# The last channel piece's high parts written over those of the piece ahead, tile by tile

### What is the reference?

```python
h = rms_norm(x, norm_mix_w[i])
qa, ka, va, z, xbc, dt_raw, qs, ks_, vs, gate_logits = split_cols(h @ w_in[i])
...
def ssd_mixer(z, xbc, dt_raw, conv_w, conv_b, dt_bias, a_log, d_skip, norm_w):
    xbc = jax.nn.silu(causal_depthwise_conv(xbc, conv_w, conv_b))
    xs, bm, cm = jnp.split(xbc, [SSD_INNER, SSD_INNER + SSD_GROUPS * SSD_STATE], axis=-1)
    ...
    y = ssd_chunked_scan(xs, dt, a, bm, cm) + d_skip.astype(jnp.float32)[:, None] * xs.astype(jnp.float32)
```

### What does the change do?

The last piece's high parts go to 48 KB, over those of the piece ahead: the first column tile's half once xs2 has been computed, the second half, in parts of 256 and 768 elements per partition, once xs6 has been. ScalarE and VectorE take these splits behind the convolution of xs2 and around that of xs6. The 8 KB at 40 KB become a buffer for weights when xs5 has been computed; before, the 8 KB at 48 KB became one when xs6 had been.

```diff
-    put(xs[2], ("silu", 6), ("x_turn", 3), first=[("split", x_p[3])])
-    put(xs[6], ("silu", 7), ("y_products", 1), ("x_turn", 4))
+    then(("tile", xs[2]), ("drain", xs[2]), ("conv", xs[2]), ("split_tile", (x_p[3], 0)), ("silu", 6), ("x_turn", 3),
+         ("tile", xs[6]), ("drain", xs[6]), ("split_tile", (x_p[3], 1)), ("conv", xs[6]), ("split_tile", (x_p[3], 2)),
+         ("silu", 7), ("y_products", 1), ("x_turn", 4))
...
-SPLIT = [0, 1] + [k for what, k in STEPS if what == "split"]
+LAST_XS = TILES[tile_of("xs", 7)][2][0]
+SPLIT = [0, 1] + [k for what, k in STEPS if what == "split"] + [LAST_XS]
...
-... "split": LAST_STEP[SPLIT[-2]], ...
+... "split": LAST_STEP[SPLIT[-3]], ...
...
-          (48, "split", None), ((40, 136), "first_tile", None), ((44, 140), "window", None), (64, "window0", None), (72, "window1", None),
+          (40, "split", None), ((48, 136), "first_tile", None), ((52, 140), "window", None), (64, "window0", None), (72, "window1", None),
...
+        def tile_part(part):
+            return slice(*((0, HALF), (HALF, HALF + 2 * P), (HALF + 2 * P, PIECE))[part])
...
+                elif kind == "split_tile":            # ScalarE
+                    n, part = k
+                    s, _, count = SLOTS[n]
+                    a.wait_ge(*tile_done(tile_of("xs", 6 if part else 2)))
+                    a.wait_ge(weights_in[s], 16 * count)
+                    cols = tile_part(part)
+                    a.activation(w_hi[HI_SLOTS[n][0]][:, cols], raw[s][:, cols], ACT.Copy).then_inc(weights_hi, 1)
...
+                elif kind == "split_tile":            # VectorE
+                    n, part = k
+                    s, cols = SLOTS[n][0], tile_part(part)
+                    v.wait_ge(weights_hi, 2 * SPLIT.index(n) + part + 1)
+                    v.tensor_tensor(w_lo[s][:, cols], raw[s][:, cols], w_hi[HI_SLOTS[n][0]][:, cols].bitcast(F32),
+                                    ALU.subtract).then_inc(lo_vec, 1)
...
-                if k0 == 0:
-                    hi_ready(n, j)
-                    lo_ready(n, j)
+                if k0 == 0 or (n, j, k0) == (LAST_XS, 1, 2):
+                    hi_ready(n, j + k0 // 2)
+                    lo_ready(n, j + k0 // 2)
```

More of the change, by code:

```diff
@@ L287 @@
 B_MADE = main_before(("tile", tile_of("xbc", 0))) + 1
-SPLIT = [0, 1] + [k for what, k in STEPS if what == "split"]
+LAST_XS = TILES[tile_of("xs", 7)][2][0]
+SPLIT = [0, 1] + [k for what, k in STEPS if what == "split"] + [LAST_XS]
 H_READ = [max(n for n, s in enumerate(MAIN) if s[0] == "x_part" and s[1][1] <= 2 * q < s[1][2]) for q in range(4)]
-LAST_XS = TILES[tile_of("xs", 7)][2][0]
 FIRST_READ = CLOSED[tile_of("xs", 3)]
-FREE_FROM = {"start": -1, "window": LAST_WINDOW, "first_tile": FIRST_READ, **{"window%d" % q: n for q, n in enumerate(H_READ)}, "split": LAST_STEP[SPLIT[-2]], "dt": main_before(("dt", 0)) - 1,
+FREE_FROM = {"start": -1, "window": LAST_WINDOW, "first_tile": FIRST_READ, **{"window%d" % q: n for q, n in enumerate(H_READ)}, "split": LAST_STEP[SPLIT[-3]], "dt": main_before(("dt", 0)) - 1,
              "scored": main_before(("sb_scores", 1)) - 1, "turned": main_before(("sb_turn", 1)) - 1,
@@ L321 @@
 SLOTS = buffers(RAW_AT, range(len(PIECES)))
-HI_SLOTS = buffers(HI_AT, SPLIT)
-assert HI_AT[HI_SLOTS[SPLIT[-2]][0]][0] == 48
-assert HI_AT[HI_SLOTS[LAST_XS][0]][0] == 40 and RAW_AT[SLOTS[LAST_XS][0]][0] == 136
+HI_SLOTS = buffers(HI_AT, SPLIT[:-1])
+HI_SLOTS[LAST_XS] = HI_SLOTS[SPLIT[-2]][0], SPLIT[-2], HI_SLOTS[SPLIT[-2]][2] + 1
+assert HI_AT[HI_SLOTS[SPLIT[-3]][0]][0] == 40
+assert HI_AT[HI_SLOTS[LAST_XS][0]][0] == 48 and RAW_AT[SLOTS[LAST_XS][0]][0] == 136
 NORM_HOME = len(PIECES) - 12
 assert all(SLOTS[n][0] != SLOTS[NORM_HOME][0] for n in range(NORM_HOME + 1, len(PIECES)))
-NORM_COUNT = 2 * len(SPLIT) + 1
+NORM_COUNT = 2 * len(SPLIT) + 2
 IN_TWO = [b for b, (a, _, _) in enumerate(RAW_AT) if isinstance(a, tuple)]
@@ L559, in _ @@
                          "bias": (swa_turned, 1), "window": (pe_done, LAST_WINDOW + 1), "first_tile": (pe_done, FIRST_READ + 1),
-                         **{"window%d" % q: (pe_done, n + 1) for q, n in enumerate(H_READ)}, "split": (pe_done, LAST_STEP[SPLIT[-2]] + 1), "gated": (pe_done, CLOSED[tile_of("gb")] + 1)}
+                         **{"window%d" % q: (pe_done, n + 1) for q, n in enumerate(H_READ)}, "split": (pe_done, LAST_STEP[SPLIT[-3]] + 1), "gated": (pe_done, CLOSED[tile_of("gb")] + 1)}
             def load_piece(n):
```

### What did one profiled run look like?

How to read it: one execution, slowest core, us unless ns; L and a number is a source line. 1 busy time by engine, 2 the same in 40 slices (tenths; PEclk the granted TensorE clock), 3 DMA queues, 4 the chain that set the end, 5 groups by cost and what they waited for, 6 DMA issues and landing times.

```text
span 269.2 us, 3755 instructions; the slowest of 8 cores (267.7 to 269.2 us)
## 1 busy us (share of the span) xinstructions
PE 261.6 (97%) x1503; PEld 161.2 (60%) x1503; DVE 125.7 (47%) x227; ACT 83.2 (31%) x130; POOL 11.8 (4%) x34
## 2 busy tenths in 40 slices
PE   8999999999999999999999999999999999999992
PEld 8888663855656857648667877744753333333461
DVE  1888715055515973646876776458331110101212
ACT  2658261333439474724242422121000020000101
POOL 2000270000000020000000000000000000000000
PEclk9999999999999999999999999999999999999997
DMA  6999999999989979999999937899999999999941
GB/s 146 295 341 325 341 332 330 290 320 344 332 304 324 321 257 324 323 310 340 342 342 349 337 147 202 312 302 327 330 347 352 343 347 347 344 345 341 313 175 39
DMA packets 14756, 82.00 MB, mean 305 GB/s; under 512 B 1642, under 2 KB 3474, under 8 KB 6036
## 3 DMA queue, kind: packets, MB, share of 16 engines
q1 hardware_dynamic: 14516, 81.57, 91.6%
q10 hardware_dynamic: 224, 0.20, 0.2%
HBM read 81.49 MB, written 0.27 MB: 304 GB/s over the span
## 4 chain that ended last, share of the span: by engine, by line
PE 64%; issue 29%; DVE 3%; ACT 1%; POOL 0%; POOLq 0%; ACTq 0%; DVEq 0%
PE pj L1278 29%; PE pj L1249 10%; PE pj L1345 4%; PE mx L1345 4%; PE mx L1296 3%; PE mx L1249 3%; PE mx L1486 2%; PE mx L1494 1%; PE pj L1289 1%; DVE w_lo L911 1%; DVE xsT L890 1%; PE mx L1419 1%; PE mx L1432 1%; PE mx L1445 1%; PE mx L1370 1%
## 5 line engine op out<-in xcount | busy, mean ns | idle before, releaser
L1278 PE MATMUL pj<-h_split,w_hi 128*128 128x512 f32 x224 | 70.7, 397 | 0.0
L1278 PEld LDWEIGHTS pj<-h_split,w_hi 128*128 128x128 f32 x224 | 40.9, 188 | 11.6 <-issue 3.6
L1278 PE MATMUL pj<-h_split,w_lo 128*128 128x512 f32 x112 | 43.8, 391 | 0.0
L1249 PE MATMUL pj<-raw,hown 128*64 128x512 f32 x128 | 29.6, 599 | 0.0
L911 DVE TENSOR_TENSOR w_lo<-raw,w_hi 128x1024 fp32r<-128x1024 f32 x18 | 21.2, 1221 | 16.3 <-ACT w_hi L728 16.3
L1249 PE MATMUL pj<-raw,h2T 128*64 128x512 f32 x128 | 28.4, 594 | 0.0
L890 DVE SCALAR_TENSOR_TENSOR xsT<-tok,cols,xsT 128x509 f32<-128x509 f32 (+2 forms) x30 | 22.5, 750 | 10.2 <-ACT xsT L714 9.5
L1278 PEld LDWEIGHTS pj<-h_split,w_lo 128*128 128x128 f32 x112 | 21.0, 188 | 4.6
L1249 PE MATMUL mx<-raw,fT 128*64 128x512 f32 x96 | 22.0, 596 | 0.0
L728 ACT ACTIVATE w_hi<-raw 128x1024 fp32r<-128x1024 f32 x18 | 18.0, 1050 | 6.4 <-DMA raw<-weights 6.4
L1249 PEld LDWEIGHTS pj<-raw,h2T 128*64 128x64 f32 x128 | 9.0, 137 | 17.0 <-issue 16.9
(11 more groups left out here) (250 smaller groups left out, 314.5 us busy)
## 6 DMA issues: line engine op xcount, KB each, us to landing
raw<-weights SPq DMA_DIRECT2D x72, 1024.0 KB, 16.0
raw<-weights SPq DMA_DIRECT2D x6, 512.0 KB, 9.8
xin<-x_window SPq DMA_DIRECT2D x8, 128.0 KB, 6.9
xin<-x_window SPq DMA_DIRECT2D x4, 256.0 KB, 9.8
trev<-rel_rows SPq DMA_DIRECT2D x2, 128.0 KB, 11.4
x_own<-x_own SPq DMA_DIRECT2D x2, 128.0 KB, 14.0
wdt<-w_dt SPq DMA_DIRECT2D x1, 128.0 KB, 16.0
out<-yout SPq DMA_DIRECT2D x1, 128.0 KB, 2.4
```

Source lines behind the costliest of these rows:

```text
L1249: m = pe.matmul(dst[OWN * h:OWN * h + OWN, first:first + cols.stop - cols.start], tokens(PIECES[n][5] + kk), w, start=opens and kk == 0, s ...
L1278: m = pe.matmul(dst, w[:, kk, :], h_rows(h, kk), start=kk == 0 and x == 0, stop=kk == KT - 1 and x == 2)
```

### How fast was the old version?

| what | before |
|---|---|
| median of the runs | 271.11 us |
| the profiled execution's own time | 270.94 us |
| its span on the slowest core (core 0) | 269.2 us |
| spans of the 8 cores | 267.7 to 269.2 us |
| TensorE matmul busy | 261.6 us (97%) |
| VectorE, ScalarE busy | 125.7 us (47%), 83.2 us (31%) |
| bytes moved by the core | 82.00 MB, mean 305 GB/s |
| GB/s in the slices 20 to 27 of 40 | 342 342 349 337 147 202 312 302 |
| end of tile xs5, xs2, xs6, xs3 on TensorE | about 147.7, 155.2, 161.1, 170.6 us |

### What did the forecast say?

TensorE was taken to bound the kernel from the change nearly to the end. The sum was +0.25 us, less perhaps 0.1 us for a slightly fuller stream, so 271.25 us, range 270.6 to 271.8.

### Faster or slower?

Change in run time: +0.29%.

| | before | after |
|---|---|---|
| median of the runs (8 each) | 271.08 us | 271.76 us |
| lowest and highest | 270.85 to 271.5 | 271.53 to 272.1 |
| ratio to before, 95% interval | | 1.0029 (1.0020 to 1.0038) |
| mean of the eight cores' spans in the profiled execution | 268.5 us | 269.1 us |
| the same mean over all executions with the spans on record (30 and 8) | 268.52 us | 269.23 us |

What follows compares the result with a forecast made beforehand.

Steps and rivals of the forecast that it cites:

- The transpose comes about 0.25 us later: At the transpose behind xs6's convolution and silu: xs6's drain starts some 0.25 us later, so the transpose comes about 0.25 us later.
- The 0.1 us that a fuller stream of weights was to give back: In the stream of weight loads: a slightly fuller stream takes perhaps 0.1 us off the added time.
- y_products up to 0.1 us later: Behind xs2's convolution: VectorE's first low part, 1.18 us, delays the scaling y_products waits for, costing up to 0.1 us.
- The 3 us won by the load turn into idleness: In the DMA stream: later loads keep their gates, so the 3 us won become idleness; little of 0.56 us returns.
- The rest of the kernel hides nothing: From the change nearly to the end: TensorE's matmuls fill every stretch, except one 0.56 us weight wait before the last product.

### Why was the prediction wrong?

The kernel became slower by 0.68 us (271.08 to 271.76, ratio 1.0029, interval 1.0020 to 1.0038). The prediction said 271.25 us and held a difference of under 0.2% to be likeliest. The measured time lies 0.04 us inside the upper end of its range, 271.8 us, but by luck: no term of the prediction is the cost that was found.

**The main cause.** The split of 256 elements of the last channel piece was put, on ScalarE, behind its first operation of the convolution of xs6, and on VectorE ahead of its three. VectorE had to wait for the rounded part and then subtract before it could go on with the convolution. That put 0.65 us more between the drain and VectorE's three operations (from 1.63 to 2.28 us), and silu and a transpose stand right behind them. At the transpose the weight load had been waiting 0.38 us and the matmuls not at all, so nothing was left there to hide a delay: the waits became 1.12 to 1.14 and 0.70 to 0.71 us, on every core. With ScalarE's rounding alone moved ahead of the convolution, the kernel took 270.96 us, as before; with the load put back alone and the splits left, it took 271.69 us, where the kernel before took 271.12 us beside both. With 512 elements in that place instead of 256, the wait of the matmuls grew from 0.71 to 1.17 us.

**"The transpose comes about 0.25 us later": this step failed.** It had the right place, the chain from the drain of xs6 through convolution and silu to the transpose, and it counted only that the drain starts late. The drain was late by 0.12 us: before, it started 0.43 us behind the start of the tile's last matmul (160.72 to 161.15 us), after, 0.55 us (160.58 to 161.13). Against that it was sized at 0.25 us. The 0.65 us of the small split has no term in the prediction, and no reason is given for leaving it out. It would have cost next to nothing if ScalarE rounded ahead of its convolution operation, as the kernel with that one edit shows. The code says otherwise: that operation is emitted in the step named "drain", ahead of the split, and the step named "conv" is VectorE's alone. With that order seen, the timeline of before would have given most of it. VectorE waited 0.94 us for ScalarE's operation; anything that had to start on ScalarE behind it and be finished on VectorE ahead of the three was added to that wait. The changed kernel shows 0.41 us on the chain for the rounding and 0.43 us for the subtraction of 256 elements, of which some 0.2 us overlap the ends of their neighbours. 0.12 and 0.65 make 0.77 us, and the distance of the two load issues around the transpose, one gated by TensorE's work ahead of it and one by its work behind it, grew by 0.73 to 0.78 us, core by core. The 0.1 us that a fuller stream of weights was to give back did not show.

**"y_products up to 0.1 us later": it came no later.** The products that use the transposed tiles were to wait for a scaling on VectorE, behind the split of 1024 elements. The weight loads of y_products start 0.32 us behind the start of the last matmul of xs6 both before (160.72 to 161.04) and after (160.58 to 160.90), on every core.

**"The 3 us won by the load turn into idleness": right, as far as the traces go.** The DMA engines moved 176 instead of 10 GB/s from 158 to 162 us on core 7, and 211 instead of 268 GB/s in the ten microseconds behind, where the next loads wait for TensorE. Of the wait for weights at the end, 0.56 us on the slowest core before, 0.41 us stood on the slowest core after; of the other cores one had 0.14 us before, and none after. With the rounding moved ahead of the convolution, the kernel with the earlier load took 270.96 us and without it 271.12 us, which the intervals do not tell apart; averaged over the cores the spans were 268.53 and 268.55 us.

**The rest of the kernel hides nothing.** From the transpose of y to the first of the last sums, TensorE takes 77.9 us on core 1 both before (185.38 to 263.31) and after (186.78 to 264.71), and 77.9 to 78.1 us on all the others but core 0 before and core 7 after, which wait for weights. Ahead of the transpose of y it is idle for 0.37 to 0.38 us on every core before and after, so that wait for VectorE took up none of the delay either. What is lost at 166 us is still lost at the end, less only what a wait for weights gives back. That step of the prediction held.

**The order within an engine decided whether the work cost anything, its size how much.** After the change VectorE stood idle for 1.25 us until the small rounded part came, at 163.07 us, although the operation behind it had all its inputs at 162.73 us, when ScalarE's convolution operation ended. The Trainium skill, in "TensorE: Matmul & The Clock Gate", section "Architectural detail: the array is 16× 32×32, not 1× 128×128", states that ScalarE and VectorE are strict in-order queues. The trace agrees, by the 0.34 us for which VectorE stood idle with that operation ready. The three subtractions of 1024, 768 and 256 elements took 1215, 955 and 426 ns. The Trainium skill, in "VectorE: DVE Perf Modes", section "The TRN2 errata — SBUF-src ops pay a fixed extra latency per instruction", states a fixed cost per instruction and (N+151)/0.96 ns for a float32 tensor_tensor, which gives 1224, 957 and 424 ns; the trace agrees. Cutting 1024 elements into 768 and 256 cost VectorE 0.17 us (1381 for 1215 ns); the place of the small part cost the chain 0.65 us.

### What carries over to other kernels?

Put a small piece of work where the engine that runs it would wait anyway, and check this for each engine by the order of its own instructions: here the same two operations, of some 0.4 us each, cost 0.65 us behind ScalarE's link of a chain and nothing ahead of it. A step's name in a shared list doesn't say which engine does what in it; read each engine's branch before counting a gap as free. Ask of a buffer that comes free earlier whether the loads behind it keep their gates: here they did, TensorE was the engine that bounds, and the earlier load was worth nothing that the runs could show.

### What was not expected of the hardware?

Nothing in the hardware's behaviour was new. Of the measurement: 0.46 us more of idle time on TensorE on every core moved the median of six runs by 0.18 us, and the span averaged over the cores by 0.37 us. The time is that of the slowest core, and the spans of the eight cores in one execution lie 1.6 us apart (268.2 to 269.8 us). Most of that is there before the change acts: at the end of xs5 the cores stand 1.46 us apart in the same execution. The wait for weights at the end is 0 to 0.56 us, on core 0 before and on core 7 after. At this size the traces and spans of all cores tell more than the time of the slowest.
